# A transformer block's loads, halo pieces and weight transfers put in another order

## The edit

The norm row is loaded as one row of 4 KB and spread over the partitions by two products with a row of ones, in place of a load of 128 copies. The loads of w_in begin when the third tile of x has landed, and the first quarter comes in two halves, which group 0's z_v takes one after the other. The halo's GLU is one group of products, one tanh, one multiply and one store, between the second and the third channel block. The loads of wst and bsb are issued after the first GLU store, and their use on VectorE stands before the fourth GLU. The squares of tiles 4 to 7 stand between group 0's GELUs. w_out is loaded after the transposes of tiles 4 to 7. For the FFN, w_down's first portion is loaded after the transpose of its tile 7, and the second portion of all weights after that of tile 15; its input tiles from 2 on are scaled earlier, or one at a time between multiplies.

```diff
@@ -148,6 +148,9 @@
         ones = uT[1][:, 0:128]
+        g1row = place(o_out, [128, D], F32)
+        sigh = place(o_out + 8192, [128, 128], F32)
+        hsth = place(o_out + 8704, [128, 128], BF16)
 
...
@@ -179,12 +182,8 @@
 
-
-        def glu_halo(k):
-            return 2 * k
-
         def glu_of(g, k):
-            return 2 * k + 1 if g == 0 else 8 + 4 * (g - 1) + k
+            return 4 * g + k
 
...
@@ -209,28 +208,29 @@
             load_x_first(0)
-            sp.dma_start(out=grow[:], in_=rows_d[:, 0:D]).then_inc(s["d_g1"], 16)
+            sp.dma_start(out=g1row[0:1, :], in_=rows_d[0:1, 0:D]).then_inc(s["d_g1"], 16)
             sp.dma_start(out=cpk[:], in_=cpk_d).then_inc(s["d_cpk"], 16)
...
             sp.dma_start(out=xh[0:HALO, :], in_=xh_d).then_inc(s["d_xh"], 16)
-            sp.dma_start(out=wstf[:], in_=wst_d.rearrange("p (h i) -> p h i", h=4)).then_inc(s["d_wst"], 16)
-            sp.dma_start(out=bsb[:], in_=bsb_d.rearrange("p (h i) -> p h i", h=4)).then_inc(s["d_bsb"], 16)
 
...
 
-            def store_h(m, k, cols, n):
+            def store_h(g, k):
+                m = glu_of(g, k)
+                lo = HALO + 512 * g
                 sp.wait_ge(s["v_glu"], m + 1)
-                sp.dma_start(out=h_d[128 * k:128 * k + 128, cols:cols + n], in_=hst[m % 2][:, 0:n]).then_inc(
-                    s[f"d_hst{m % 2}"], 16)
+                sp.dma_start(out=h_d[128 * k:128 * k + 128, lo:lo + 512], in_=hst[m % 2]).then_inc(s[f"d_hst{m % 2}"], 16)
 
...
                 sp.wait_ge(s["d_hst1"], 16 * ((m + 1) // 2))
-                if g >= 1:
+                if g == 0:
+                    sp.wait_ge(s["d_hsth"], 16)
+                else:
                     sp.wait_ge(s["p_cv"], 4 * (g - 1) + 2 * hf + 2)
...
@@ -253,15 +253,20 @@
 
-            sp.wait_ge(s["d_wb1"], 16)
+            store_h(0, 0)
+            sp.dma_start(out=wstf[:], in_=wst_d.rearrange("p (h i) -> p h i", h=4)).then_inc(s["d_wst"], 16)
+            sp.dma_start(out=bsb[:], in_=bsb_d.rearrange("p (h i) -> p h i", h=4)).then_inc(s["d_bsb"], 16)
+            store_h(0, 1)
+            sp.wait_ge(s["v_gluh"], 1)
+            sp.dma_start(out=h_d[:, 0:HALO].rearrange("(k c) t -> c k t", c=128),
+                         in_=hsth.rearrange("p (k t) -> p k t", k=4)).then_inc(s["d_hsth"], 16)
+            load_hs(0, 0)
             sp.wait_ge(s["a_sq1"], 4)
...
                 load_x(4 + k)
-            for k in range(4):
-                store_h(glu_halo(k), k, 0, HALO)
-                store_h(glu_of(0, k), k, HALO, 512)
-                if k % 2 == 1:
-                    load_hs(0, k // 2)
+            store_h(0, 2)
+            store_h(0, 3)
+            load_hs(0, 1)
             for t in range(4, 8):
...
@@ -273,7 +278,7 @@
                 for k in range(4):
-                    store_h(glu_of(g, k), k, HALO + 512 * g, 512)
+                    store_h(g, k)
                     if k % 2 == 1:
...
@@ -322,7 +327,7 @@
 
-            def load_portion(p):
+            def load_gate_up(p):
                 b, n, f0 = p % 2, PORTIONS[p], OFFS[p] * 1024
...
@@ -330,26 +335,30 @@
                     gp.dma_start(out=wub[b][:, lo:hi], in_=wu_d[:, f0 + lo:f0 + hi]).then_inc(s[done], 16)
+
+            def load_down(p):
+                b, n, f0 = p % 2, PORTIONS[p], OFFS[p] * 1024
                 if p >= 2:
...
 
-            def load_win(q, done):
-                gp.dma_start(out=win_f[:, 4096 * q:4096 * q + 4096], in_=win_d[:, 4096 * q:4096 * q + 4096]).then_inc(
-                    s[done], 16)
+            def load_win(q, lo, hi, done):
+                lo, hi = 4096 * q + lo, 4096 * q + hi
+                gp.dma_start(out=win_f[:, lo:hi], in_=win_d[:, lo:hi]).then_inc(s[done], 16)
 
             gp.memset(half, -0.5).then_inc(s["g_half"], 1)
-            gp.wait_ge(s["d_x0"], 16)
-            load_win(0, "d_wv")
             gp.wait_ge(s["g_half"], 1)
             x_rsqrt(0)
-            load_win(1, "d_wb0")
+            gp.wait_ge(s["d_x2"], 16)
+            load_win(0, 0, 2048, "d_wv0")
+            load_win(0, 2048, 4096, "d_wv1")
             x_rsqrt(1)
-            load_win(2, "d_wb1")
+            load_win(1, 0, 4096, "d_wb0")
             x_rsqrt(2)
-            load_win(3, "d_wu")
-            for n in range(3, 5):
-                x_rsqrt(n)
+            load_win(2, 0, 4096, "d_wb1")
+            x_rsqrt(3)
+            load_win(3, 0, 4096, "d_wu")
+            x_rsqrt(4)
             for i in range(NG):
...
@@ -360,20 +369,25 @@
                     if i == 0:
+                        gp.wait_ge(*dma_T(tile_of(7)))
                         gp.dma_start(out=wout_f[:], in_=wout_d).then_inc(s["d_wout"], 16)
...
                     gp.wait_ge(s["p_zu"], 4 * NG)
-                    load_portion(0)
+                    load_gate_up(0)
                 if i >= 1:
...
                 c_rsqrt(4 * (NG - 1) + j)
+            gp.wait_ge(*dma_T(1 + NT + 7))
+            load_down(0)
             for j in range(4):
                 h_rsqrt(4 * (NG - 1) + j)
-            load_portion(1)
-            for p in range(2, NP):
-                load_portion(p)
+            for n in range(2 * NT - 1, 2 * NT + 1):
+                gp.wait_ge(*dma_T(n))
+            for p in range(1, NP):
+                load_gate_up(p)
+                load_down(p)
             for t in range(NT):
...
@@ -397,28 +411,36 @@
 
-            def glu(m, k, rhs_of, ncols, banks):
+            def z_b(g, k):
+                m = glu_of(g, k)
                 pe.wait_ge(s[f"d_wb{k // 2}"], 16)
-                bg, ba = banks
+                bg, ba = ZB_BANKS[k]
                 for b, c0 in ((bg, 256 + 128 * (k % 2)), (ba, 128 * (k % 2))):
...
                     for dc in range(8):
-                        ins = pe.matmul(bank(b, ncols), lhsT=win[:, 1 + k // 2, dc, c0:c0 + 128], rhs=rhs_of(dc),
+                        ins = pe.matmul(bank(b), lhsT=win[:, 1 + k // 2, dc, c0:c0 + 128], rhs=xsT[g % 2][:, dc, :],
                                         start=(dc == 0), stop=(dc == 7))
...
 
-            def z_b(g, k):
-                glu(glu_of(g, k), k, lambda dc: xsT[g % 2][:, dc, :], 512, ZB_BANKS[k])
+            def z_halo():
+
+                wait_bank(6, 7)
+                pe.wait_ge(s["a_T"], HALO_N + 1)
+                pe.wait_ge(s["d_wb0"], 16)
+                pe.wait_ge(s["d_wb1"], 16)
+                for k in range(4):
+                    for b, c0 in ((6, 256 + 128 * (k % 2)), (7, 128 * (k % 2))):
+                        for dc in range(8):
+                            ins = pe.matmul(bank(b)[:, HALO * k:HALO * k + HALO], lhsT=win[:, 1 + k // 2, dc, c0:c0 + 128],
+                                            rhs=xsTh[:, dc, :], start=(dc == 0), stop=(dc == 7))
+                ins.then_inc(s["p_zh"], 1)
+                held[6] = held[7] = (s["v_gluh"], 1)
 
...
                 wait_bank(b)
-                if t < 4:
-                    pe.wait_ge(s["a_T"], t + 1)
-                else:
-                    pe.wait_ge(*dma_T(tile_of(t)))
-                pe.wait_ge(s["d_wv"], 16)
+                pe.wait_ge(*dma_T(tile_of(t)))
                 for dc in range(8):
...
@@ -523,20 +545,37 @@
 
+
+            pe.wait_ge(s["v_ones"], 1)
+            pe.wait_ge(s["d_g1"], 16)
+            for hf in range(2):
+                ins = pe.matmul(bank(4 + hf), lhsT=ones[0:1, :], rhs=g1row[0:1, 512 * hf:512 * hf + 512], start=True, stop=True)
+            ins.then_inc(s["p_g"], 1)
+            held[4] = held[5] = (s["v_grow"], 1)
             pe.wait_ge(s["v_small"], 1)
...
                 transposes(j, j % 2)
-                if j >= 1:
-                    z_v(0, j - 1)
             transposes(HALO_N, 0, HALO)
-            z_v(0, 3)
+
+            for hf in range(2):
+                pe.wait_ge(s[f"d_wv{hf}"], 16)
+                for j in range(4):
+                    b = ZV_BANKS[j]
+                    if hf == 0:
+                        wait_bank(b)
+                        pe.wait_ge(s["a_T"], j + 1)
+                    for dc in range(4 * hf, 4 * hf + 4):
+                        ins = pe.matmul(bank(b), lhsT=xsT[0][:, dc, 128 * j:128 * j + 128], rhs=win[:, 0, dc, :],
+                                        start=(dc == 0), stop=(dc == 7))
+                    if hf == 1:
+                        ins.then_inc(s["p_zv"], 1)
+                        held[b] = (s["a_gv"], j + 1)
             for i in range(NG):
...
                     for k in range(4):
-                        if k == 0:
-                            pe.wait_ge(s["a_T"], HALO_N + 1)
-                        glu(glu_halo(k), k, lambda dc: xsTh[:, dc, :], HALO, (6, 7))
+                        if k == 2:
+                            z_halo()
                         z_b(0, k)
...
@@ -638,12 +677,11 @@
 
-            def tanh(m, b, ncols=512):
+            def tanh(m, b):
                 act.wait_ge(s["p_zb"], 2 * m + 1)
...
                     act.wait_ge(s["v_glu"], m - 1)
```

(69 more changed lines are left out.)

## The program it belongs to

```python
xn = rms_norm(h, norm1_g)
z = jnp.einsum('bsd,de->bse', xn, w_in)                 # 1024 -> 2048
y_a = gmlp_spatial_gating(z[..., :1024], ...)           # gelu; u * (W_s LN(v) + b) per 128 positions
y_b = conformer_conv_module(z[..., 1024:], ...)         # GLU, causal depthwise conv of 31 taps, LN, silu
h = h + jnp.einsum('bse,ed->bsd', concat(y_a, y_b), w_out)
h = h + swiglu(rms_norm(h, norm2_g), w_gate, w_up, w_down)   # hidden 2816
return rms_norm(h, final_norm_g)
```

## Baseline

| | us |
|---|---|
| time before, median of 3 runs | 768.43 (767.79 to 769.66) |
| the profiled execution, its own time | 771.28 |
| its span on the slowest core (core 5) | 769.7 |
| TensorE matmuls busy | 687.5 (89%) |
| VectorE busy | 324.6 (42%) |
| ScalarE busy | 171.6 (22%) |
| TensorE waiting, before 310 us, in the three longest waits behind the start | 11.29, 9.40, 16.98 |

### Its profile

How to read it: one execution, slowest core, us unless ns; L and a number is a source line. 1 busy time by engine, 2 the same in 40 slices (tenths; PEclk the granted TensorE clock), 3 DMA queues, 4 the chain that set the end, 5 groups by cost and what they waited for, 6 DMA issues and landing times.

```text
span 769.7 us, 10992 instructions; the slowest of 8 cores (758.7 to 769.7 us)
## 1 busy us (share of the span) xinstructions
PE 687.5 (89%) x3690; PEld 317.2 (41%) x3690; DVE 324.6 (42%) x390; ACT 171.6 (22%) x283; POOL 85.2 (11%) x197
## 2 busy tenths in 40 slices
PE   1748589999999739999999999999999999999994
PEld 0324234444444315444444444444444444444441
DVE  1344346365375227335323323333333333335567
ACT  3212334344424302201011011011101111112332
POOL 2010322131131101110010000010001000001112
PEclk9969879999999959999999999999999999999998
DMA  8946846608308982186024200053005300001224
GB/s 199 187 135 131 132 142 127 182 8 154 67 14 167 124 133 54 23 159 129 1 39 78 49 0 1 1 110 55 1 0 105 60 1 0 1 1 56 110 85 189
DMA packets 51045, 61.79 MB, mean 80 GB/s; under 512 B 32016, under 2 KB 42384, under 8 KB 49712
## 3 DMA queue, kind: packets, MB, share of 16 engines
q1 hardware_dynamic: 46672, 37.49, 20.2%
q0 software_dynamic: 4320, 23.59, 17.9%
HBM read 66.81 MB, written 10.52 MB: 100 GB/s over the span
## 4 chain that ended last, share of the span: by engine, by line
PE 77%; DMA 11%; DVE 5%; issue 3%; ACT 1%; POOL 1%; SPq 1%; DVEq 0%; POOLq 0%; ACTq 0%
PE psall L508 40%; PE psall L521 19%; PE psall L493 6%; DMA arena<-arena 6%; DMA arena<-wst 4%; PE psall L406 4%; PE psall L444 3%; PE psall L457 2%; PE psall L423 2%; DMA h_scratch<-arena 1%; DVE arena L770 1%; POOL arena L302 1%; ACT arena L631 1%; PE psall L479 1%; DVE arena L865 1%
## 5 line engine op out<-in xcount | busy, mean ns | idle before, releaser
L508 PE MATMUL psall<-arena 128*128 128x512 bf16 x1408 | 318.6, 381 | 17.0 <-DMA arena<-arena 17.0
L508 PEld LDWEIGHTS psall<-arena 128*128 128x128 bf16 x1408 | 138.1, 98 | 184.4 <-issue 19.9
L521 PE MATMUL psall<-arena 128*128 128x512 bf16 x704 | 164.8, 379 | 1.3 <-DVE arena L831 1.2
L825 DVE TENSOR_TENSOR arena<-arena,psall 128x512 bf16<-128x512 f32 x88 | 60.4, 687 | 177.5 <-PE psall L508 177.5
L831 DVE TENSOR_TENSOR arena<-arena,psall 128x1024 f32<-128x1024 f32 x80 | 97.6, 1221 | 84.8 <-PE psall L521 84.8
L666 ACT ACTIVATE arena<-psall 128x512 f32<-128x512 f32 x88 | 52.3, 594 | 336.0 <-PE psall L508 336.0
L521 PEld LDWEIGHTS psall<-arena 128*128 128x128 bf16 x704 | 68.7, 98 | 85.1 <-issue 2.7
L600 ACT ACTIVATE arena<-arena 128x1024 bf16<-128x1024 f32 (+1 forms) x49 | 51.8, 1056 | 108.8 <-DVE arena L817 47.5
L406 PE MATMUL psall<-arena 128*128 128x512 bf16 (+1 forms) x320 | 61.2, 348 | 15.2 <-DVE arena L765 15.1
L298 POOL TENSOR_SCALAR arena<-arena 128x1 f32<-128x1 f32 (+1 forms) x81 | 21.5, 266 | 376.5 <-ACT arena L600 271.6
L747 DVE SCALAR_TENSOR_TENSOR arena<-arena 128x1024 bf16<-128x1024 f32 (+1 forms) x33 | 41.6, 1281 | 49.4 <-DMA arena<-arena 32.1
(11 more groups left out here) (47 smaller groups left out, 258.2 us busy)
## 6 DMA issues: line engine op xcount, KB each, us to landing
arena<-h_scratch SPq DMA_DIRECT2D x32, 270.0 KB, 5.3
arena<-x SPq DMA_DIRECT2D x16, 512.0 KB, 7.9
y<-arena SPq DMA_DIRECT2D x16, 512.0 KB, 2.6
arena<-w_in POOLq DMA_DIRECT2D x4, 1024.0 KB, 20.5
arena<-w_gate POOLq DMA_DIRECT2D x8, 512.0 KB, 7.8
arena<-w_up POOLq DMA_DIRECT2D x8, 512.0 KB, 10.3
arena<-w_down POOLq DMA_DIRECT2D x3, 1024.0 KB, 7.5
arena<-w_down POOLq DMA_DIRECT2D x2, 1280.0 KB, 28.7
```

The costliest lines, as they stand in the source:

```text
L508: ins = pe.matmul(bank(bk), lhsT=wt[:, 1024 * c + 128 * dc:1024 * c + 128 * dc + 128], rhs=hnT[g][:, dc, :], start=(dc == 0), stop=(dc == 7))
L521: ins = pe.matmul(bank(bk + hf), lhsT=actT[ui % 2][:, c, 128 * j:128 * j + 128], rhs=wdb[p % 2][:, 1024 * c + 512 * hf:1024 * c + 512 * hf ...
L825: dve.tensor_tensor(out=actT[ui % 2][:, c, :], in0=sl[m % 2], in1=bank(PU_BANKS[m % 2]), op=ALU.mult).then_inc(s["v_act"], 1)
```

## Forecast, written ahead of the run

The prediction took TensorE to bound the kernel and summed 768.4 - 20 - 10 - 12 + 2 = 728 us, with 714 to 745 us in 8 of 10 cases.

## Timing with the edit

Run time went down by 1.5%.

The changed kernel takes 758.33 us (median of 4 runs), the kernel before 769.04 us beside it; the ratio is 0.9854, with a 95% interval of 0.9826 to 0.9882. It is faster by 1.5%, about 11 us, where 40 us were forecast.

What follows compares the result with a forecast made beforehand.

Steps and rivals of the forecast that it cites:

- three idle stretches: TensorE idle before 310 us: 11.29 us ahead of the input projection's convolution half, 9.40 in group 1's first projection, 16.98 before first gate products.
- with w_out behind them I expect 10 us off: Second gap, group 1's first projection: its last two transposing transfers took 14.59 us beside w_out's load; moving w_out saves 10 us.
- The early wait for wst and the small halo pieces, 20 us: Group 0's projections: without VectorE's early wait for wst and the GLUs' halo waits they end near 46 us, not 66.
- The transposes of tiles 4 to 7 beside w_out, 10 us: Gap in group 1's first projection: transposes slowed by w_out's load, one alone landing in 4.04 us; 10 us off.
- The transposes of the FFN's tiles beside the weights, 12 us: Before the first gate products: 29.35 us transpose wait beside FFN weights; tiles 2, 3 still meet gate/up loads, so 12 off, not 17.
- Stalls of VectorE in the FFN's first units, 2 us: FFN input tiles 8 to 11 now sit between multiplies and their transposes meet the late w_down load: 2 us lost.
- The FFN behind that, no change: From 310 us on, nothing of the change removes a wait from TensorE: 0 us.

## Looking back

### Why the prediction was wrong, point by point

The forecast was 728 us (714 to 745). It summed three idle stretches that the change takes from TensorE (20, 10 and 12 us) and 2 us for stalls of VectorE. Measured were 758.33 us. The direction was right; the step that failed is the middle of the sum, "with w_out behind them I expect 10 us off", and with it a term put at nothing: what the moved loads and tiles do to the engines' lists at their new places. The stage of those 10 us became 7.7 us longer, and the one after it, which had no term, 8.5 us. **The main cause of the measured outcome: the change kept the transposes apart from the weight loads and freed TensorE's first projections from VectorE's early chain, which saved 34.7 us of TensorE's time in two stages, but moved other work into places of the in-order lists where it holds TensorE up, which gave 22 us back in three others.** An engine works through its list in order, so what stands behind a wait is held by it too. The figures are those of the slowest core before and after; on the mean of the eight cores they are 28.6 and 17.6 us. With two of the moved loads put elsewhere and one tile's scaling behind a multiply, the kernel took 742.57 us.

- *The early wait for wst and the small halo pieces, 20 us.* Nearly right in size; the mechanism is shown only in part. Group 0's projections end at 49.4 us and not at 65.9, 16.5 us earlier, and the 11.29 us wait for VectorE, which the forecast put down to wst, is gone. But in the trace before, VectorE itself waited 3.62 us for wst; a product of 4.42 us and group 0's LayerNorms stood behind that, ahead of the halo multiply that TensorE waited for. The change also made the halo one group, after which TensorE does not need that multiply between its channel blocks. No run separates the two, so how much of the 16.5 us is due to wst is open.
- *The transposes of tiles 4 to 7 beside w_out, 10 us.* The 9.40 us wait for them went, but the stage from the spatial constants to group 0's output product became 7.7 us longer, not 10 us shorter. Two moved loads are the main cause. The loads of x tiles 4 to 7 were issued at 51.6 us and not at 35.2, behind a store and a reload; put ahead of the first GLU store again, they brought this stage 6.4 us back, and the stage before it became 1.6 us longer. And w_out, kept from the transposes, met the loads of x tiles 8 to 11 instead: one tile took 22.45 us, ScalarE's square waited for it with the GLU's tanh behind it, and TensorE waited 10.13 us. With w_out issued after tile 11 had landed, the wait was 1.61 us, this stage 6.3 us shorter, and the kernel took 750.46 to 751.65 us. With both edits the stage was 12.6 us shorter, which is 4.9 us below the kernel before and still not the 10 us of the forecast: a wait of 5.16 us for the shifted GLU result was left in it, and its cause is open.
- *The transposes of the FFN's tiles beside the weights, 12 us.* Here the gain was larger, 18.2 us from group 2's output product to the first gate product. A part of that is the core compared: before, this stage took 39.32 us there and 32.9 to 36.2 us on the other cores, and the mean gain is 13.6 us. And the forecast left 5 us of wait standing, because it took the weight loads and the transposes to start at about the same time. They did not: transposes at 236.2 us, loads at 243.45 us. What kept them apart was a new wait of VectorE, which had the scaling of tiles 2 and 3 ahead of the gate multiplies and there waited 5.57 us for earlier transposes. It cost TensorE 6.48 us and slow products after it, 8.5 us in all, which the forecast did not have. It was no plain loss: with that scaling behind the gates, the loads started ahead of the transposes, VectorE's next tile was released 19.1 us after the transposes' issue, with the banks of an output product behind it, and the kernel took 768 us, as long as before the change. With the loads made to wait for tile 3's transpose instead, VectorE's next tile was released after 4.5 us and the two stages took 136.2 and not 140.9 us, but the weights came 3.26 us late and the following stage gave 3.7 us back on the slowest core (752.57 to 757.80 us). How to keep both without either wait is open.
- *Stalls of VectorE in the FFN's first units, 2 us.* The mechanism was right, the size was off: the stage behind the first gate product grew by 5.8 us. VectorE waited for a buffer of tile 10, held by a transpose that ran beside w_down, with a multiply behind it; TensorE's output product waited 4.31 us and its 64 products then took 15.66 us. With tile 10 behind that multiply (and the two loads moved) the wait was 1.30 us, the products took 13.97 us, and the stage 42.5 and not 47.3 us.
- *The FFN behind that, no change.* Right: 446.2 us after and 445.9 us before.

The Trainium skill, on the page "DMA: Bandwidth & Descriptors" in its section "Issuing engines are not separate DMA queues", says that transfers started by ScalarE, SyncE or GpSimd all end up on the same 16 DMA engines and interleave there. The traces agree: a transpose from the sync queue beside weight loads from GpSimd's queue released its buffer after 19.1 us, with those loads held back after 4.5 us.

### What to carry to other kernels

When a transfer is moved out of one collision, look up what is in flight at its new place, and which in-order list waits for that: the gain is the wait that goes, less the one that comes. A wait in the way may also be what keeps two later transfers apart, so before it is removed, ask what will start earlier with it. Cut both timelines at the same products of the engine that bounds the kernel, and a small difference at the end comes apart into the large ones it is made of.

### What the runs showed of the hardware

A wait of TensorE cost more than its own length, because the products behind it ran at a lower granted clock. The windows of the changed kernel behind its 10.13 us wait:

```profile
104.70:108.50 3.80, 3.80 (x10) 0.50 0.10 35
108.50:110.20 1.70, 1.70 (x12) 1.00 0.22 77
```

For 3.8 us the granted clock was 0.50, the lower of its two levels (1.2 GHz), and then 1.00 (2.4 GHz): 16 products took 5.46 us, where the same 16 take 3.61 us in the next group. Behind the 4.31 us wait 64 products took 15.66 us, behind 1.30 us in another run 13.97 us. And the time from a transposing transfer's issue to the release of its buffer went from 4.5 to 19.1 us with gate and up loads beside it, a factor of four, while the DMA engines' share was about full in both stretches (1.01 from 232.3 to 238.0 us in the run without them beside it, 1.08 from 237.6 to 256.8 us in the other).
